# Attention scores as 64-row matmuls in three PSUM units, with gain multiplies on GpSimd

**Profiler page.** One profiled execution on the slowest core, in us unless ns is written; L12 is line 12 of the kernel. 1 busy time (PEld: TensorE's weight loads), 2 busy tenths in 40 slices (PEclk: granted clock), 3 DMA queues, 4 the chain that ended last, 5 costly groups with the idle time before them and its releaser, 6 DMA issues.

```text
span 3005.1 us, 63535 instructions; the slowest of 8 cores (2996.6 to 3005.1 us)
## 1 busy us (share of the span) xinstructions
PE 2927.6 (97%) x23656; PEld 2096.5 (70%) x23656; DVE 1866.2 (62%) x2725; ACT 1455.5 (48%) x2084; POOL 708.7 (24%) x1023
## 2 busy tenths in 40 slices
PE   5999989999999999998999999999999999999998
PEld 3666667767768768676676666756686786776875
DVE  1554556657657558565666676666585675775764
ACT  3544544535436336352555546565363463553643
POOL 1221123213214123132010101024232332322322
PEclk8999999999999999999999999999999999999999
DMA  9788671110210211374122121259412021021011
GB/s 174 169 175 194 165 177 49 64 71 26 74 67 19 78 43 50 95 159 99 62 74 86 64 87 70 79 118 183 87 57 78 22 71 71 15 85 62 25 57 43
DMA packets 119565, 258.84 MB, mean 86 GB/s; under 512 B 11488, under 2 KB 57824, under 8 KB 119136
## 3 DMA queue, kind: packets, MB, share of 16 engines
q1 hardware_dynamic: 57024, 205.23, 19.7%
q0 software_dynamic: 62240, 49.55, 12.4%
HBM read 237.19 MB, written 67.11 MB: 101 GB/s over the span
## 4 chain that ended last, share of the span: by engine, by line
PE 95%; DMA 2%; ACT 1%; issue 1%; DVE 1%; POOL 0%; ACTq 0%; DVEq 0%; POOLq 0%; SPq 0%
PE ps L669 41%; PE ps L683 20%; PE ps L1084 7%; PE ps L1076 7%; PE ps L353 4%; PE ps L342 4%; PE ps L379 3%; PE ps L1110 3%; PE ps L1144 2%; PE ps L96 2%; DMA big<-a_w_in 1%; ACT big L1203 1%; PE ps L1116 1%; DMA big<-hin 1%; PE ps L367 0%
## 5 line engine op out<-in xcount | busy, mean ns | idle before, releaser
L669 PE MATMUL ps<-big 128*128 128x258 bf16 x11264 | 1244.9, 273 | 3.9 <-DVE big L486 3.8
L669 PEld LDWEIGHTS ps<-big 128*128 128x128 bf16 x11264 | 1095.5, 97 | 154.0 <-issue 4.5
L718 ACT ACTIVATE big<-ps,big 128x512 f32<-128x512 f32 x704 | 545.2, 775 | 693.3 <-PE ps L669 690.0
L840 POOL TENSOR_TENSOR big<-big 128x512 bf16<-128x512 f32 x352 | 448.9, 1276 | 1010.3 <-ACT big L725 1010.3
L683 PE MATMUL ps<-big 128*128 128x512 bf16 x2816 | 615.1, 379 | 0.0
L777 DVE SCALAR_TENSOR_TENSOR big<-ps,big 128x512 f32<-128x512 f32 x704 | 527.0, 749 | 129.2 <-ACT big L718 109.8
L780 DVE SCALAR_TENSOR_TENSOR big<-ps,big 128x512 f32<-128x512 f32 x704 | 528.5, 751 | 75.4 <-DVE big L777 2.7
L683 PEld LDWEIGHTS ps<-big 128*128 128x128 bf16 x2816 | 274.3, 98 | 322.0
L1203 ACT ACTIVATE big<-ps 128x512 bf16<-128x512 f32 (+2 forms) x368 | 289.1, 818 | 293.7 <-PE ps L1110 256.8
L788 DVE TENSOR_TENSOR big<-ps,big 128x1024 f32<-128x1024 f32 x64 | 78.4, 1225 | 446.7 <-PE ps L683 374.4
L142 ACT ACTIVATE big<-big 128x1024 bf16<-128x1024 f32 x192 | 202.0, 1053 | 286.3 <-DVE big L788 275.3
(11 more groups left out here) (70 smaller groups left out, 1848.7 us busy)
## 6 DMA issues: line engine op xcount, KB each, us to landing
big<-hmid SPq DMA_DIRECT2D x192, 512.0 KB, 3.9
hmid<-big SPq DMA_DIRECT2D x96, 512.0 KB, 2.9
big<-hin SPq DMA_DIRECT2D x64, 512.0 KB, 7.1
big<-f_w_in POOLq DMA_DIRECT2D x43, 512.0 KB, 14.0
hout<-big SPq DMA_DIRECT2D x32, 512.0 KB, 2.6
big<-f_w_down POOLq DMA_DIRECT2D x22, 512.0 KB, 37.9
big<-a_w_in POOLq DMA_DIRECT2D x4, 1024.0 KB, 27.7
big<-w_kv POOLq DMA_DIRECT2D x4, 1024.0 KB, 15.2
```

The costliest lines, as they stand in the source:

```text
L669: ins = e.matmul(out, lhsT=self.up_weight(j, half, k), rhs=self.hnT[:, k, blk * 256:blk * 256 + 258], start=(k == 0), stop=(k == 7))
L718: e.activation(out=self.halves(acc), in_=self.shifted(t, j, half, 2), func=AF.Identity, scale=self.cw[:, f, 2:3], bias=self.cw[:, f, 3:4]) ...
L840: e.tensor_tensor(out=self.gated[:, j, :], in0=self.accG[n % 3], in1=self.accU[n % 3], op=ALU.mult).then_inc(self.s_prod, 1)
```

**Starting point.**

- median of 3 runs: 3007.96 us (3007.04 to 3448.09)
- the profiled execution: 3006.67 us, span 3005.1 us on the slowest core
- spans of the 8 cores: 2996.6 to 3005.1 us
- TensorE busy: 2927.6 us (97%)
- VectorE, ScalarE, GpSimd busy: 1866.2 us (62%), 1455.5 us (48%), 708.7 us (24%)
- granted TensorE clock, mean of a core: 0.992 to 0.994

**Computes.**

```python
k, v = split(rmsnorm(h, kv_norm_g) @ w_kv)            # shared K/V
q = rmsnorm(h, b_norm_g) @ w_q * HEAD_DIM ** -0.5
for each chunk c of 64 queries:                        # keys: 9 chunks, BAND = 576
    sc = einsum('bqhd,bkhd->bhqk', q_c, k_band) + rel_bias[:, clip(q - k, -128, 128)]
    p  = softmax(where(key position >= 0, sc, NEG_INF))
    o_c = einsum('bhqk,bkhd->bqhd', p, v_band)
h = h + o @ w_o
```

**Modification.**

- Scores: `Qz` gives way to a `Q` without padding. Each 128-row score matmul becomes two matmuls of 64 rows, one for each head of the pair, on partitions 0 to 63 and 64 to 127, with outputs in the two banks of a unit.
- Three PSUM units hold the three groups of a pair's scores, which are now issued in a row. The products with V take banks of the beside unit in turn with the projections; the unit of their own is gone.
- Transposes go to the first score unit, at pairs 2 to 5. For tiles from 1 on VectorE copies the raw transpose once, and GpSimd makes the two multiplies by gain from it (before: two multiplies by VectorE straight from PSUM). There are two pairs of `hnT` tiles.
- ScalarE makes all four Q copies of a tile (before: two, of two instructions each; VectorE made the other two), and squares and scales rows at other pairs, one tile further ahead.

```diff
-    SPARE = {3: ("OT", 0), 4: ("OT", 1), 6: ("T", 0), 7: ("T", 1)}
+    SPARE = {2: ("T", 0), 3: ("OT", 0), 4: ("T", 1), 5: ("OT", 1)}
...
-    SQUARE_AT = {0: 0, 4: 1}
-    SCALE_AT = {1: 0, 5: 1}
+    SIZE = (256, 256, 128)
+
+    SQUARE_AT = {4: 0, 6: 1}
+    SCALE_AT = {5: 0, 7: 1}
...
-        self.score_units = [(n - 4) % 4, (n - 1) % 4]
+        self.score_units = [(n - 2) % 4, (n - 1) % 4, (n - 4) % 4]
         self.beside_unit = (n - 3) % 4
-        self.pv_unit = (n - 2) % 4
...
     def pv_at(self, n):
-        return (2 * self.pv_unit + n % 2) * 512
+        return self.bank_of("PV", n, 0) * 512
...
             for p in range(8):
-                self.pe_score(e, t, p, 0)
-                self.pe_score(e, t, p, 1)
-                self.pe_beside(e, self.BESIDE[p, 0], t)
-                self.pe_score(e, t, p, 2)
+                for g in range(3):
+                    self.pe_score(e, t, p, g)
+                self.pe_work(e, self.BESIDE[p, 0], t)
                 if self.spare(t, p) is not None:
-                    self.pe_transpose(e, *self.spare(t, p), self.spare_bank(t, p))
-                self.pe_beside(e, self.BESIDE[p, 1], t)
+                    self.pe_spare(e, *self.spare(t, p), (self.s_exp, self.score[t, p, 0] + 1))
+                self.pe_work(e, self.BESIDE[p, 1], t)
                 if 8 * t + p >= 1:
                     self.pe_pv(e, 8 * t + p - 1)
...
         for r, place in self.blocks(t, g):
-            K = self.KT[:, p, self.key_rows(t, r)]
-            if g < 2:
-                ins = e.matmul(self.core.ps[:, base + place * 512: base + (place + 1) * 512], lhsT=K, rhs=Q,
-                               start=True, stop=True)
-            else:
-                b = 1 if r == 1 else 0
-                out = self.core.ps[:, base + place * 256: base + (place + 1) * 256].rearrange(
-                    "p (a b) -> p a b", a=2, b=128)
-                ins = e.matmul(out, lhsT=K, rhs=Qb[:, :, b * 128:(b + 1) * 128], start=True, stop=True)
+            qcols = slice(0, 256) if g < 2 else slice(128, 256) if r == 1 else slice(0, 128)
+            for odd in range(2):
+                half = slice(64 * odd, 64 * odd + 64)
+                at = base + odd * 512 + place * size
+                ins = e.matmul(self.core.ps[:, at:at + size], lhsT=self.KT[half, p, self.key_rows(t, r)],
+                               rhs=self.Q[t % 2][half, p, qcols], start=True, stop=True)
         ins.then_inc(self.s_S, 1)
...
     def act(self, e):
-        self.act_Q(e, 0, 0)
-        self.act_Q(e, 0, 1)
+        self.rows.act_pair(e, self.BASE // 2 + 2)
+        for q in range(4):
+            self.act_Q(e, 0, q)
...
-        self.core.dve_gain_copy(e, self.hnT_kv[:, :, cols], bank, self.core.g_kv).then_inc(self.s_hkv, 1)
-        self.core.dve_gain_copy(e, self.hnT_q[:, :, cols], bank, self.core.g_q).then_inc(self.rows.s_hnT, 1)
...
         elif tt < self.NTL:
-            self.dve_hnT(e, tt, q, bank, (self.s_pV, 4 * tt))
...
+            e.tensor_copy(out=self.raw, in_=self.core.bank_bf(bank)).then_inc(self.s_raw, 1)
...
+    def pool_hnT(self, e, tt, q):
+
+        cols = slice(q * 128, (q + 1) * 128)
+        e.wait_ge(self.s_raw, 2 * (tt - 1) + q + 1)
...
+        for dst, gain, sem in ((self.hnT_kv, self.core.g_kv, self.s_hkv), (self.hnT_q, self.core.g_q, self.rows.s_hnT)):
+            e.tensor_tensor(out=dst[tt % 2][:, :, cols], in0=self.raw, in1=gain.unsqueeze(2).to_broadcast([128, 8, 128]),
+                            op=ALU.mult).then_inc(sem, 1)
```

More of the change, by code:

```diff
@@ L897, in __init__ @@
         self.V = c.at(ZONE_D, [8, 16, 66], BF16)
-        self.Qz = [c.at(ZONE_D + 16896 + 8192 * i, [8, 512], BF16) for i in range(2)]
+        self.Q = [c.at(ZONE_D + 16896 + 4096 * i, [8, 256], BF16) for i in range(2)]
         self.PT = [c.at(ZONE_D + 33280 + 5120 * i, [2560], BF16) for i in range(2)]
@@ L901, in __init__ @@
         self.OT = c.at(ZONE_G + 30720, [8, 256], BF16)
-        self.hnT_kv = c.at(rows.hnT_at, [8, 256], BF16)
-        self.hnT_q = c.at(rows.hnT_at + 4096, [8, 256], BF16)
+        self.raw = c.at(ZONE_G + 20480, [8, 128], BF16)
+        self.hnT_kv = [c.at(at, [8, 256], BF16) for at in (rows.hnT_at, ZONE_D + 25088)]
+        self.hnT_q = [c.at(at + 4096, [8, 256], BF16) for at in (rows.hnT_at, ZONE_D + 25088)]
         self.rc = [c.const([4], F32) for _ in range(2)]
@@ L939, in __init__ @@
         self.taken = [self.before[self.beside_unit]] * 2
-        for key in self.BESIDE:
-            self.count_beside(self.BESIDE[key], -1)
-        self.count_beside(self.SECOND, -1)
-        for t in range(self.NTL):
-            for key in self.BESIDE:
-                self.count_beside(self.BESIDE[key], t)
-        self.count_beside(self.TAIL, self.NTL)
+        self.spare_turn = {}
+        self.spare_taken = []
+        for name in ("K", "Q", "V"):
+            for q in range(4):
+                self.count_beside(name, 0, q)
+        self.count_spare("T", 1, 0)
+        self.count_spare("T", 1, 1)
+        for t in range(self.NTL):
+            for p in range(8):
+                self.count_work(self.BESIDE[p, 0], t)
+                if self.spare(t, p) is not None:
+                    self.count_spare(*self.spare(t, p))
+                self.count_work(self.BESIDE[p, 1], t)
+                if 8 * t + p >= 1:
+                    self.count_beside("PV", 8 * t + p - 1, 0)
+        self.count_beside("PV", 8 * self.NTL - 1, 0)
+        for q in range(2):
+            self.count_spare("OT", self.NTL - 1, q)
+        for q in range(4):
+            self.count_beside("wo", self.NTL - 1, q)
         self.score = {}
+        self.score_before = {}
+        last = {}
         for t in range(self.NTL):
@@ L953, in __init__ @@
                         self.score[t, p, g] = len(self.score)
[L955 to L960, removed]
+                        if g in last:
+                            self.score_before[t, p, g] = last[g]
+                        last[g] = self.score[t, p, g]
         self.masked = [t for t in range(self.NTL) if t % self.PER_SEQ >= 2]
     def units_after(self):
-        last = {self.score_units[0]: (self.s_exp, len(self.score)), self.score_units[1]: (self.s_exp, len(self.score)),
-                self.beside_unit: (self.s_h, 4 * self.NTL), self.pv_unit: (self.s_O, 8 * self.NTL)}
-        return [last[u] for u in range(4)]
+        n = len(self.score)
+        last = [(self.s_OT, 2 * self.NTL), (self.s_exp, n), (self.s_exp, n), (self.s_h, 4 * self.NTL)]
+        order = self.score_units + [self.beside_unit]
+        return [None] * order[1] + [last[(order.index((order[1] + i) % 4))] for i in range(4)]
     def in_range(self, name, tt):
@@ L972, in taken_out, with count_work, count_beside, count_spare @@
     def taken_out(self, name, tt, q):
+        if name == "T" and tt < self.NTL:
+            return self.s_raw, 2 * (tt - 1) + q + 1
         return {"T": (self.rows.s_hnT, self.BASE + 2 * tt + q + 1), "K": (self.s_K, 4 * tt + q + 1),
[L974 to L978, removed]
+                "Q": (self.s_Q, 4 * tt + q + 1), "V": (self.s_V, 4 * tt + q + 1), "OT": (self.s_OT, 2 * tt + q + 1),
+                "wo": (self.s_h, 4 * tt + q + 1), "PV": (self.s_O, tt + 1)}[name]
+    def count_work(self, work, t):
         for name, q in work:
[L980 to L983, removed]
+            if self.in_range(name, t + self.AHEAD[name]):
+                self.count_beside(name, t + self.AHEAD[name], q)
+    def count_beside(self, name, tt, q):
+        self.turn[name, tt, q] = len(self.taken)
+        self.taken.append(self.taken_out(name, tt, q))
+    def count_spare(self, name, tt, q):
+        self.spare_turn[name, tt, q] = len(self.spare_taken)
+        self.spare_taken.append(self.taken_out(name, tt, q))
     def spare(self, t, p):
@@ L1039, in pe @@
         self.pe_pv(e, 8 * self.NTL - 1)
-        self.pe_beside(e, self.TAIL, self.NTL)
-    def pe_beside(self, e, work, t):
-        for name, q in work:
[L1044 to L1062, removed]
@@ L1064, in pe_transpose, with pe_work, pe_beside @@
-    def pe_transpose(self, e, name, tt, q, bank):
+        for q in range(2):
+            self.pe_spare(e, "OT", self.NTL - 1, q, (self.s_exp, len(self.score)))
+        for q in range(4):
+            self.pe_beside(e, "wo", self.NTL - 1, q)
+    def pe_work(self, e, work, t):
+        for name, q in work:
+            if self.in_range(name, t + self.AHEAD[name]):
+                self.pe_beside(e, name, t + self.AHEAD[name], q)
+    def pe_beside(self, e, name, tt, q):
+        b = self.pe_wait_bank(e, name, tt, q)
+        if tt == 0 and q == 0:
+            e.wait_ge(self.s_w[("K", "Q", "V", "wo").index(name)], 32)
+        if name == "K":
+            e.wait_ge(self.s_hkv, 2 * tt + 2)
+            self.pe_cols(e, b, self.Wk, self.hnT_kv[tt % 2], q).then_inc(self.s_pK, 1)
+        if name == "Q":
+            e.wait_ge(self.rows.s_hnT, self.BASE + 2 * tt + 2)
```

(145 more changed lines are left out.)

117 lines of the change are left out of this document (42 added, 75 removed).

**Estimate beforehand.** The prediction took attention to be bound by TensorE, busy 98.85 of 100 us, and summed 3008 - 60 (overlap) - 8 (third unit) + 20 (mode changes) + 3 (start) = 2963 us, with a range of 2922 to 3018 us.

**Outcome.** The kernel now needs 0.74% less time.

| | before | after |
|---|---|---|
| median of five executions | 3007.96 us | 2984.07 us |
| ratio to before, 95% interval | | 0.9926 (0.9911 to 0.9941) |
| profiled execution, span of its slowest core | 3006.67, 3005.1 us | 2984.07, 2982.5 us |
| attention, first projection to first ConvFFN matmul, slowest core | 700.2 us | 676.6 us |

The kernel is 0.74% faster, which is 22 us by the ratio and 24 us by the medians, where 45 us were forecast. All of the gain lies in attention: its first projection starts at 1360.47 us before and at 1359.31 us after, the first matmul behind it at 2060.72 us and 2035.87 us. (So the stage before runs from 1360 to 2061 us, not from about 1370 to about 2050 us.)

A forecast was written before the change was run, and what follows sets the result against it.

The forecast's parts named there:

- Half of 119 us of score matmuls: Attention scores on TensorE: two 64-row matmuls on different halves of the array run at once, saving 60 us.
- Two changes of mode per pair of heads: Attention, 128 pairs: switching between 128-row and 64-row work costs 0 to 38 us; about half, 20 us, was taken.
- The step that failed: Attention, TensorE idle time of 11.8 us before score rows: the third PSUM unit may save about 8 us.
- other waits: Attention: VectorE and ScalarE have a third of their time free, so nothing charged apart from about 3 us at the start.
- The start of the stage: Attention's start: ScalarE normalises two blocks of rows before it copies Q, adding about 3 us.
- Moving the multiplies by gain to GpSimd: Attention: VectorE gives multiplies to GpSimd; nothing charged, as VectorE has a third of its time free.

**Why the prediction was right in its direction and wrong in its size.**

The forecast was 2963 us, 45 us less; measured were 2984 us, 22 to 24 us less (ratio 0.9926, 0.9911 to 0.9941), inside the stated range and in the forecast direction. The main cause of the outcome is that the 64-row score matmuls of two heads run at the same time, which takes about 60 us off TensorE; 25 us of that go into changing the array between 128-row and 64-row work, and about 11 us into waits and a lower clock. With 128-row score matmuls over the same columns, and all else as changed, the kernel took as long as the kernel before (ratio 0.9999, 0.9987 to 1.0011), so nothing else in the change makes it faster on balance.

- Half of 119 us of score matmuls, 60 us, should go. It did: the two heads' matmuls start 3 to 5 ns apart, and the next two follow 109 ns later, which is the time of one. (The 119 us are 560 times 0.213 us; the pair that was read, 1.08 us for five times 512 columns, gives 0.216 us, a difference of 2 us.)
- Two changes of mode per pair of heads were charged with 20 us, half of 38 us, from an estimate of 0.15 us each, by which a 65-column matmul outlasts its own issue. A change costs 0.096 us and nothing hides it: 0.19 us in 128 pairs are 25 us. So the size came out near by two errors against each other, a price too high and half of it hidden. With four changes per pair the kernel was 25 us slower than the changed one (ratio 1.0009).
- The step that failed: the third PSUM unit for scores was to save about 8 us of the idle time before scores, and other waits were charged with nothing but 3 us at the start, since VectorE and ScalarE have a third of their time free. TensorE's waits before scores did fall by 9.0 us, from 11.8 to 2.8 us, but those of the whole stage rose by 6.4 us, from 25.8 to 32.2 us. The third unit had little to save where most of the work is: of the 11.8 us only 2.1 us lay in the twelve middle tiles (2 to 7 and 9 to 14), where the idle time of all rows went from 9.9 to 8.6 us. Nor was the work given to GpSimd free: its multiplies hold up VectorE's, so the products with V wait 0.62 us for a copy of V in most tiles (8.5 us in all, 0.6 us before; 2.2 us with the multiplies back on VectorE). Free time of an engine on average does not say that a given PSUM bank is free in time. The third score unit was taken from the products with V, which now share two banks with the projections, so a projection needs the bank of the piece but one before it, which is copied out too late where the scores between them are short. In the first tile of the second sequence, waits of 0.4 to 0.6 us in front of projections came up to 4.0 us, where TensorE had idled 0.5 us, and the tile took 38.9 us instead of 35.2 us; with banks of their own for the products with V there it took 35.4 us.
- The start of the stage, charged with 3 us, was undersized too: the first products with V came 4.3 us later in the stage. ScalarE's Q copies stood behind rows from memory that landed at 1370 and 1374 us, and TensorE waited 7.6 us. With the Q copies put before the work on these rows, 5.2 us of waiting reappeared at the V projection; the kernel was 4 to 6 us faster on its slowest core, 2.8 us of it at the start, but only 0.7 us faster in the mean of the eight cores.
- Not forecast at all: the clock. In the slowest core the mean granted clock of the last tile was 0.79 after and 1.00 before.

The last tile in the windows view: after on the slowest core, after on core 4, and before on its slowest core:

```profile
1995.00:2035.00 40.00, 32.42 (x340) 20.87 (x341) 20.48 (x51) 15.98 (x21) 2.77 (x14) 0.79 0.97 185
```

```profile
1993.00:2030.00 37.00, 27.75 (x335) 17.74 (x332) 20.25 (x49) 15.14 (x20) 3.27 (x15) 1.00 0.96 185
```

```profile
2024.00:2060.00 36.00, 28.98 (x305) 16.40 (x306) 19.86 (x49) 18.73 (x24) 3.42 (x16) 1.00 1.01 199
```

At half clock (1.2 GHz) the 12 scores of a pair take 1.25 us, at full clock 0.72 us, and projection matmuls of 256 columns start every 213 ns (at the start of the stage) instead of every 109 ns. Timeline of TensorE after, in the stretch at half clock and behind it:

```profile
2004.07 1.25 PE L1140 MATMUL ps<-big 64*128 64x256 bf16 x12
...
2017.90 0.72 PE L1140 MATMUL ps<-big 64*128 64x256 bf16 x12
```

On the slowest cores the clock record of the trace has the stage at half clock for 10.2 us before and for 23.9 us after. If work there takes twice as long, that cost 4.6 us before and 9.1 us after (an estimate from these stretches without their idle time). The account of the stage is thus -60 (overlap) + 25 (changes of mode) + 6 (waits) + 5 (clock) = -24 us against -23.6 us measured. No run held the clock fixed, but core 4, at half clock for 6.8 us of the stage in both kernels and never in the last tile, bears it out: its attention took 698.2 us before and 671.1 us after, 27.1 us less. Why the clock fell in the last tile on seven of eight cores after, and on none before, stays open. On the slowest core TensorE was busy for 2.95 of the 5 us before the fall at 1999.9 us; on core 4 it was busy for 3.17 us of the same 5 us of the tile and the clock did not fall.

Moving the multiplies by gain to GpSimd was expected to cost or bring nothing. With them back on VectorE the kernel was 6 to 8 us slower: the transposes then hold the first score unit for two multiplies of 1.22 us instead of one copy of 0.68 us, and the waits before scores are 17.6 us instead of 2.8 us. This part of the change is worth having in this schedule, and it offsets part of what the sharing of banks costs.

**What to carry to other kernels.**

Head pairs of 64 rows on the two halves of the array halve the time of score matmuls, but each change of mode costs (0.096 us here), so issue the scores of a pair in a row and price the changes against half the columns between two of them. In the first tile of a sequence, with 4 matmuls between changes, nothing is won: 0.27 us and one more 0.10 us before it, against 0.33 us with 128 rows. When one use of PSUM gets more banks, follow the bank that was taken away through the stretch with the least work between two uses of it, and look at the first and last tiles by themselves, since the middle tiles show the gain (2.5 us of 43.8 us) and the start, the first tile of a sequence and the end show what is given back. Look at more than the slowest core, too: with ScalarE's Q copies put first it gained 4 to 6 us, the mean of eight cores 0.7 us.

**What the runs showed of the hardware.**

- A change between 128-row and 64-row matmuls costs 0.096 us of TensorE's time in either direction, far less than the 0.163 us by which a matmul outlasts its own issue (mean 379 ns for 512 columns that are issued every 216 ns).
- A VectorE multiply of two bf16 operands in SBUF, 128x512, takes 0.42 us alone and up to 2.4 us while GpSimd multiplies. Timeline after:

```profile
1485.63 3.74 POOL L1393 TENSOR_TENSOR big<-big 128x1024 bf16<-128x1024 bf16 x2
1487.25 2.40 DVE L1311 TENSOR_TENSOR big<-big 128x512 bf16<-128x512 bf16 x1 [0.72 <-ACT big L1222]
```

  Its end at 1489.65 us is 0.3 us behind the end of GpSimd's second multiply. The products with V then wait 0.62 us for a copy of V, once per tile; with the multiplies on VectorE the longest of these took 0.43 us and that wait is gone. The Trainium skill, "SBUF — State Buffer", "SBUF: two separate sides", says that such a VectorE operation and a GpSimd operation that reads SBUF exclude each other for a whole instruction; the trace agrees.
- The lower clock at the end of the stage differs by core: the mean granted clock of 1960 to 2040 us after was 0.89 on two cores and 1.00 on another, with the same program, and attention took 676.6 and 677.3 us on the two and 671.1 us on the third.
